# A hybrid decoder step: a ring of six weight slots, earlier first keys and pages, and conditioning blocks moved to the output stage

## The edit

The ring has six slots. Slots 0 to 3 take the conditioning blocks; slot 5 is for `w_in` in twelve blocks of 1 MB, which alternate between its halves; slot 4 holds the queries, keys and values of the attention, which had buffers of their own, until the last request is done. A request's pages go by halves to slots 0, 1, 2, 3 and 5 in turn. The pages of the first request stand in the list between the `w_in` blocks 4 to 6; the first window has moved to an area that is free when the states of the scans have been written out, and half of the second request's pages follow it. The expert weights go round all six slots. Of layer 1's conditioning blocks, eight instead of four are computed in layer 0's output stage, and the other four stand behind chunks 0 to 3 of layer 1's projection. The pages of a request wait until the same half of the request before has landed.

Core of the diff (the renaming of semaphores and the moving of small buffers are left out):

```diff
-RING = 4
+RING = 6
+SCAN_SLOT = 2
+HALF_SLOTS = (0, 1, 2, 3, 5)
+IN_SLOT = 5
...
+        att = ring[4]
+        qA_, qC_, kP_ = att[:, 0:640], att[:, 640:1280], att[:, 1280:2304]
+        vA_, vC_, kS_ = att[:, 2304:3072], att[:, 3072:3840], att[:, 3840:4096]
...
+        FIRST_MODS = (4, 8)
...
-            if j >= 4:
-                return 2 + n % 2, late_rows[:, n % 2, :], PS[:, 6, (j - 4) * 36:(j - 4) * 36 + 36]
+            late = j - FIRST_MODS[r]
+            if late >= 0:
+                return 2 + n % 2, late_rows[:, n % 2, :], PS[:, 6, 36 * late:36 * late + 36]
...
+        def late_mods(l, c):
+
+            first, chunks = 12 * l + FIRST_MODS[l], (7, 4)[l]
+            if c >= chunks:
+                return ()
+            return range(first + c, 12 * l + 12 if c == chunks - 1 else first + c + 1)
 
         def ring3(s, a):
             return v3(ring[s], 0, a, 4096 // a)
 
-
-        cvo = big[:, 8876:9388]
+        def in_block(i):
+            return v3(ring[IN_SLOT], 2048 * (i % 2), 8, 256)
+
+        def page_slot(b, x):
+            return HALF_SLOTS[(2 * b + x) % len(HALF_SLOTS)]
...
-            window = [big[:, 5376 * i:5376 * i + 5376] for i in range(2)]
+            window = [big[:, 6400:11776], big[:, 0:5376]]
...
-        STREAM = [("w_in", 0), ("w_ada", 4), ("w_ada", 5), ("w_in", 1), ("w_ada", 6), ("w_ada", 7), ("w_ada", 8), ("w_ada", 9),
-                  ("w_in", 2), ("w_ada", 10), ("w_ada", 11), ("w_in", 3), ("w_in", 4), ("w_in", 5)]
+        STREAM = [("w_in", 0), ("w_in", 1), ("w_ada", 4), ("w_ada", 5), ("w_ada", 6), ("w_ada", 7), ("w_ada", 8), ("w_in", 2),
+                  ("w_ada", 9), ("w_ada", 10), ("w_in", 3), ("w_ada", 11), ("w_in", 4), ("pages", 0), ("w_in", 5), ("pages", 1),
+                  *(("w_in", i) for i in range(6, 12))]
+        def stream(l):
+            return [(kind, j) for kind, j in STREAM if kind != "w_ada" or j >= FIRST_MODS[l]]
+
         order = []
         for l in range(DEPTH):
             if l == 0:
                 order += [("w_ada", 0, j, j, sem["mod_rows_mm"], j + 1) for j in range(4)]
-            for kind, j in STREAM:
+            for kind, j in stream(l):
                 if kind == "w_in":
-                    order.append(("w_in", l, j, j % 2, sem["proj_mm"], 32 * l + 4 * j + 4))
+                    order.append(("w_in", l, j, IN_SLOT, sem["proj_mm"], 32 * l + 2 * j + 2))
+                elif kind == "w_ada":
+                    order.append(("w_ada", l, j, j % 4, sem["mod_rows_mm"], 12 * l + j + 1))
                 else:
-                    order.append(("w_ada", l, j, 2 + j % 2, sem["mod_rows_mm"], 12 * l + j + 1))
-            order += [("pages", l, b, 2 * (b % 2) + x, sem["c_rows_mm"], DB * l + b + 1) for b in range(DB) for x in range(2)]
-            order += [("w_out", l, j, j, sem["proj_mm"], 32 * l + 28 + 4 * j) for j in range(2)]
+                    order.append(("pages", l, j, page_slot(0, j), sem["c_rows_mm"], DB * l + 1))
+            order += [("pages", l, 2 * b + x, page_slot(b, x), sem["c_rows_mm"], DB * l + b + 1) for b in range(1, DB) for x in range(2)]
+            order.append(("att", l, 0, 4, sem["unit_out_mm"], DB * l + DB))
+            order += [("w_out", l, j, j + 1, sem["proj_mm"], 32 * l + 28 + 4 * j) for j in range(2)]
             if l == 0:
-                order += [("w_ada", 1, j, (j + 2) % RING, sem["mod_rows_mm"], 13 + j) for j in range(4)]
+                order += [("w_ada", 1, j, slot, sem["mod_rows_mm"], 13 + j) for j, slot in enumerate((3, 5, 0, 4, 1, 2, 3, 5))]
             order += [("moe", l, q, q % RING, used, 6 * NE * l + q // 2 * 4) for q in range(3 * NE)]
-        prior, fill = [], {}
-        last_in, fills = [None] * RING, [0] * RING
+        ROUNDS = 3 * GE // RING
+        place_of, prior, fill = {}, [], {}
+        last_in, fills = [[None, None] for _ in range(RING)], [[0, 0] for _ in range(RING)]
         for n, (kind, l, j, slot, _, _) in enumerate(order):
-            prior.append(last_in[slot])
-            last_in[slot] = n
-            if kind != "pages":
-                fills[slot] += 1
-                fill[kind, l, j] = (slot, fills[slot])
+            place_of[kind, l, j] = n
+            halves = (j % 2,) if kind == "w_in" else (0, 1)
+            before = [last_in[slot][h] for h in halves if last_in[slot][h] is not None]
+            prior.append(max(before) if before else None)
+            for h in halves:
+                last_in[slot][h] = n
+                if kind not in ("pages", "att"):
+                    fills[slot][h] += 1
+            fill[kind, l, j] = (slot, fills[slot][halves[0]])
...
+            def load_in(l, i):
+
+                n = place_of["w_in", l, i]
+                if prior[n] is not None:
+                    sp.wait_ge(*freed(n, i % 2))
+                sp.dma_start(in_block(i), w_in[l, i]).then_inc((ring_half, ring_full)[i % 2][IN_SLOT], 16)
...
-            def load_page(l, b, j, page):
-
-                src = pool_kv[l, bass.ds(page, 1)].rearrange("a p n -> p (a n)")
-                sp.dma_start(seq.pages[b % 2][:, j, :], src).then_inc(pages_full[b % 2], 16)
-
-            def load_pages(l, b, numbers, half):
-
-                sp.wait_ge(*freed(blocks[0]))
-                blocks[0] += 1
-                for j in range(8 * half, 8 * half + 8):
-                    load_page(l, b, j, numbers[j])
+            def load_pages(l, b, numbers, x):
+
+                n = place_of["pages", l, 2 * b + x]
+                if prior[n] is not None:
+                    sp.wait_ge(*freed(n))
+                if l or b:
+                    sp.wait_ge(pages_full[x], 16 * (PAGES // 2) * (DB * l + b))
+                for j in range(PAGES // 2):
+                    src = pool_kv[l, bass.ds(numbers[PAGES // 2 * x + j], 1)].rearrange("a p n -> p (a n)")
+                    sp.dma_start(ring3(page_slot(b, x), PAGES // 2)[:, j, :], src).then_inc(pages_full[x], 16)
...
                 if b == 0:
+                    sp.wait_ge(sem["states_landed"], l * STATES + STATES)
+                elif b == 1:
                     sp.wait_ge(sem["tok_mm"], 5 * l + 5)
                     sp.wait_ge(sem["mixed"], l + 1)
-                elif b == 1:
-                    sp.wait_ge(outputs, l * OUTS + OUTS)
...
-                        load(w_ada[0, j])
-                for kind, j in STREAM:
-                    load((w_in if kind == "w_in" else w_ada)[l, j])
-                sp.wait_ge(ids_full, 17)
-                numbers = page_numbers(0)
-                load_pages(l, 0, numbers, 0)
+                        load("w_ada", 0, j, w_ada[0, j])
+                for kind, j in stream(l):
+                    if kind == "w_in":
+                        load_in(l, j)
+                    elif kind == "w_ada":
+                        load("w_ada", l, j, w_ada[l, j])
+                    else:
+                        if j == 0:
+                            sp.wait_ge(ids_full, 17)
+                            numbers = page_numbers(0)
+                        load_pages(l, 0, numbers, j)
                 load_window(l, 0)
-                load_pages(l, 0, numbers, 1)
-                for b in range(1, DB):
+                numbers = page_numbers(1)
+                load_pages(l, 1, numbers, 0)
+                load_window(l, 1)
+                load_pages(l, 1, numbers, 1)
+                for b in range(2, DB):
                     numbers = page_numbers(b)
+                    load_pages(l, b, numbers, 0)
                     load_window(l, b)
-                    load_pages(l, b, numbers, 0)
                     load_pages(l, b, numbers, 1)
-                load(w_out[l, 0])
-                load(w_out[l, 1])
+                for j in range(2):
+                    load("w_out", l, j, w_out[l, j])
                 if l == 0:
-                    for j in range(4):
-                        load(w_ada[1, j])
+                    for j in range(3):
+                        load("w_ada", 1, j, w_ada[1, j])
+                sp.wait_ge(outputs, l * OUTS + OUTS)
+                sp.wait_ge(late_outputs, 64 * l + 64)
+                if l == 0:
+                    for j in range(3, 8):
+                        load("w_ada", 1, j, w_ada[1, j])
...
-                    j, m = divmod(c, 4)
+                    j, m = divmod(c, 2)
                     if m == 0:
-                        full(*fill["w_in", l, j])
+                        slot, count = fill["w_in", l, j]
+                        pe.wait_ge((ring_half, ring_full)[j % 2][slot], count * 16)
                     if c >= 2:
                         pe.wait_ge(sem["proj_ev"], 32 * l + c - 1)
                     for k in range(KT8):
-                        i = mm(PS[:, c % 2, 0:T], ring3(j % 2, 8)[:, k, m * 128:(m + 1) * 128], mT[:, k, :],
+                        i = mm(PS[:, c % 2, 0:T], in_block(j)[:, k, m * 128:(m + 1) * 128], mT[:, k, :],
                                start=(k == 0), stop=(k == 7))
```

(151 more changed lines are left out.)

18 lines of the change are left out of this document (4 added, 14 removed).

## What the kernel has to compute

```python
def block(x, c, pos, p, cache):
    mod = (jax.nn.silu(c) @ p['w_ada'] + p['b_ada'])[:, None, :]
    shift1, scale1, gate1, shift2, scale2, gate2 = jnp.split(mod, 6, axis=-1)
    h = rmsnorm(x, p['g_norm1']) * (1.0 + scale1) + shift1
    mixed, new_state = token_mixing(h, pos, p, cache)
    x = x + gate1 * mixed
    h = rmsnorm(x, p['g_norm2']) * (1.0 + scale2) + shift2
    x = x + gate2 * hier_moe(h, p['w_router_grp'], p['b_router_grp'], p['w_router_exp'], p['b_router_exp'],
                             p['w_exp_gate'], p['w_exp_up'], p['w_exp_down'])
    return x, new_state
```

## Where the time went without the edit

| | |
|---|---|
| median of 3 runs | 1896.25 us (1892.4 to 1901.37) |
| the profiled execution's own time, and its span | 1894.19 us, 1892.4 us |
| TensorE busy | 1702.2 us, 90% of the span |
| VectorE, ScalarE busy | 525.0 us, 376.8 us |
| bytes moved | 609.67 MB, mean 322 GB/s |
| chain that ended last | TensorE 68%, DMA 20%, VectorE 6% |

### Profiler output for the unedited kernel

The page is one execution under the profiler, slowest core; times in us unless marked ns, Lnnn a source line. Parts: engine busy times, 40 slices in busy tenths (PEclk is TensorE's granted clock), DMA queues, the critical chain, the costliest instruction groups (busy, mean ns, idle before and its releaser), DMA issues.

```text
span 1892.4 us, 22162 instructions
## 1 busy us (share of the span) xinstructions
PE 1702.2 (90%) x9062; PEld 831.2 (44%) x9062; DVE 525.0 (28%) x1171; ACT 376.8 (20%) x705; POOL 36.5 (2%) x61
## 2 busy tenths in 40 slices
PE   5999878898999999999899996888998999999986
PEld 2567544464333333333246774444643333333322
DVE  1344456623001001010144445664310010100112
ACT  2221134413111110111032112542111110111011
POOL 1000200000000000000000011000000000000000
PEclk9999888999999999999999997997999999999999
DMA  9921399935899999999967137994449999999993
GB/s 382 385 98 62 122 397 377 367 152 232 354 419 422 422 420 421 415 422 421 413 230 276 46 108 282 384 390 174 174 183 421 421 421 421 421 422 416 421 421 149
DMA packets 112047, 609.67 MB, mean 322 GB/s; under 512 B 13252, under 2 KB 15557, under 8 KB 50243
## 3 DMA queue, kind: packets, MB, share of 16 engines
q1 hardware_dynamic: 108690, 595.77, 78.4%
q0 software_dynamic: 3248, 12.38, 1.9%
HBM read 602.29 MB, written 5.81 MB: 321 GB/s over the span
## 4 chain that ended last, share of the span: by engine, by line
PE 68%; DMA 20%; DVE 6%; SPq 2%; issue 2%; ACT 2%; DVEq 0%; POOL 0%; ACTq 0%
PE PS L1089 24%; PE PS L630 11%; DMA ring<-in_w_gate 11%; DMA ring<-in_w_down 5%; PE PS L984 4%; PE PS L1061 3%; PE PS L558 3%; PE PS L1045 3%; DMA ring<-in_pool_kv 2%; PE PS L589 2%; PE PS L1070 2%; DMA ring<-in_w_up 2%; PE PS L859 2%; PE PS L962 2%; PE PS L1053 1%
## 5 line engine op out<-in xcount | busy, mean ns | idle before, releaser
L1089 PE MATMUL PS<-ring,big 128*64 128x512 f32 x3072 | 690.6, 599 | 59.0 <-DMA ring<-in_w_gate 31.9
L1089 PEld LDWEIGHTS PS<-ring,big 128*64 128x64 f32 x3072 | 221.9, 137 | 491.1 <-issue 485.6
L1233 ACT ACTIVATE big<-PS 128x512 f32<-128x512 f32 (+8 forms) x228 | 153.1, 680 | 824.9 <-PE PS L1089 351.6
L630 PE MATMUL PS<-mT,ring 128*128 128x320 f32 x768 | 220.1, 442 | 0.0
L630 PEld LDWEIGHTS PS<-mT,ring 128*128 128x128 f32 x768 | 145.6, 193 | 60.7 <-issue 6.0
L1576 DVE TENSOR_TENSOR big<-big,PS 128x320 f32<-128x320 f32 (+3 forms) x92 | 49.9, 548 | 422.5 <-PE PS L1089 364.6
L2072 DVE COPY mT<-PS 128x512 f32<-128x512 f32 x16 | 11.1, 692 | 238.3 <-PE PS L1061 238.3
L984 PE MATMUL PS<-mT,ring 128*128 128x320 f32 x256 | 72.9, 441 | 1.0 <-ACTq L408 1.0
L558 PE MATMUL PS<-cst,big 128*128 128x128 f32 (+4 forms) x432 | 70.9, 292 | 1.0 <-ACT big L1233 1.0
L558 PEld LDWEIGHTS PS<-cst,big 128*128 128x128 f32 (+4 forms) x432 | 50.1, 147 | 47.3 <-issue 42.2
L589 PE MATMUL PS<-ring,cT 128*32 128x512 f32 x384 | 48.6, 627 | 20.5 <-DMA ring<-in_w_ada 15.6
(11 more groups left out here) (300 smaller groups left out, 1393.4 us busy)
## 6 DMA issues: line engine op xcount, KB each, us to landing
ring<-in_w_gate SPq DMA_DIRECT2D x128, 1024.0 KB, 13.6
ring<-in_w_up SPq DMA_DIRECT2D x128, 1024.0 KB, 13.4
ring<-in_w_down SPq DMA_DIRECT2D x128, 1024.0 KB, 11.0
ring<-in_pool_kv SPq DMA_DIRECT2D x256, 256.0 KB, 7.0
ring<-in_w_ada SPq DMA_DIRECT2D x48, 1024.0 KB, 8.6
big<-in_windows SPq DMA_DIRECT2D x16, 2432.0 KB, 12.1
ring<-in_w_in SPq DMA_DIRECT2D x24, 1024.0 KB, 8.6
ring<-in_w_out SPq DMA_DIRECT2D x8, 1024.0 KB, 8.8
```

The costliest lines, as they stand in the source:

```text
L630: i = mm(PS[:, c % 2, 0:T], ring3(j % 2, 8)[:, k, m * 128:(m + 1) * 128], mT[:, k, :], start=(k == 0), stop=(k == 7))
L1089: i = mm(PS[SLOTS * x:SLOTS * x + SLOTS, out_bank + half, :], stationary(k, x), w, start=(k == 0), stop=(k == steps - 1))
L1233: return nc.scalar.activation(out, in_, ACT.Copy)
```

## A guess before measuring

Bounds: page wait, then the engine chain in the requests; transfers in the experts; TensorE in layer 1's projection. Terms 15 + 17 + 8 + 10 + 11 - 5 + 3 = 59 us, 1837 from 1896, range 1815 to 1864.

## Measured

Run time went down by 1.4%.

The kernel after takes 1870.83 us (median; 1865.13 to 1873.55) against 1894.83 us: 0.9864 of the time before, with a 95% interval of 0.9827 to 0.9901. (One more run of the kernel before is in this median than in the 1896.25 us of the page before.) That is 24 us less, clear of the noise, but under the 2% from which a change counts as faster; 59 us were forecast, and the time lies above the range.

What follows compares the result with a forecast made beforehand.

Steps and rivals of the forecast that it cites:

- layer 1's projection: Layer 1's input projection: four conditioning blocks moved out, at 2.84 us each, make it 11 us shorter.
- The moved blocks: Layer 0's output stage: it takes the moved work, partly in TensorE's waits, at 5 us back.
- The requests: Sample-request stages: early pages gain an estimated 15 us in layer 0 and 17 us in layer 1.
- the first request's wait for its pages: Start of the request stages: waits of 10.3 us (layer 0) and 11.1 us (layer 1) go.
- later waits: Request stages: some later page waits also go, counted within the 15 and 17 us.
- requests follow each other at about 17 us: Request stages: the chain through all engines, 17.3 us a request, is left and sets the stage's end.
- The ring: Expert stages: six slots instead of four save 8 us in layer 0 and 10 us in layer 1.
- the forecast's mechanism: Expert stages: about 4 MB more weights are there at the start, 10 us at 412 and 399 GB/s.
- The separate slot for the input weights: Layer 0's conditioning stretch in the projection: a separate slot may give 3 us.
- The way in which the forecast could have failed: Input-weight halves: 5 us open at each of some 20 refills adds 100 us, 1937 us total; slower 0.04.

## Afterwards

### Why the prediction was wrong

**The main cause: layer 1's projection, forecast 11 us shorter, became 14.5 us longer.** The forecast took four conditioning blocks off TensorE's path there, at 2.84 us each. The arithmetic is right (with the blocks put back, the way from the first chunk to chunk 8 took 66.1 us, with the blocks moved and the list of transfers in order 54.4). The failed step is the silent one behind it, that the blocks that stay would still be there in time. All weights are issued by one engine in the order of one list. In layer 0 blocks 4 to 8 stand ahead of the third input block, which waits for chunk 1. For layer 1 the change only drops blocks 4 to 7 from the list; of the blocks still needed, one is left ahead, and the block for chunk 1 is behind an entry that waits for chunk 1. So its 2 MB start when TensorE already wants them: 9.93 us of idle time, and 9.75 more for the same reason at chunk 3. With the four blocks moved ahead in that list, and nothing else changed, both idle times were gone and the kernel took 1851.07 us instead of 1870.83, which lies inside the forecast's range of 1815 to 1864. Of the 34 us by which the forecast missed, 20 are this; the rest lies in layer 0's output stage and in the requests.

The wait sits on the issuing engine and not on bandwidth: the DMA engines were busy 0.33 of that stretch. Nor was it a wait for slots: with the list in order, SyncE issued all four blocks at that point within 4.2 us. The Trainium skill says the same of the mechanism (DMA: Bandwidth & Descriptors, "Anatomy of one DMA", a section on transfers that GpSimd issues): the DMA engines do not wait on semaphores, a wait happens on the issuing sequencer before dispatch. The trace agrees for SyncE, which issued nothing for 38.7 us and then, 0.04 us after the chunk's end, the next transfer:

```profile
SPq L509 <- PE PS L674: 62.3, 2, 38.7
```

(SyncE's waits after, 930 to 1010 us: in total, times, longest.)

**The moved blocks were to cost 5 us in layer 0's output stage; they cost 9.0.** I counted on TensorE's waits to hide half. With the blocks put back the stage took 69.4 us again, to the tenth, and the two profiles show where the cost lies. One of the four more blocks stands ahead of the router's product, where TensorE otherwise waited 2.08 us; with it, the way to the end of that product was even 1.0 us shorter (51.7 against 52.7). First the kernel after, then the one with the blocks put back:

```profile
419.11 4.50 PE L1042 MATMUL PS<-mT,par 128*36 128x320 f32 x16
```

```profile
416.71 6.16 PE L1042 MATMUL PS<-mT,par 128*36 128x320 f32 x16 [2.08 <-ACT mT L1273]
```

The other three stand between that product and the experts, where the four blocks of before already filled the waits, and this way became 10.0 us longer (26.7 against 16.7). So the move pays 9.0 us for some 11.7, and even with the list in order no gain in the total shows: 1851.07 us with the move, 1850.35 without.

**The requests were to gain 15 and 17 us; they gained 11.4 and 7.7.** The forecast took the first request's wait for its pages, 10.3 and 11.1 us on the chain that ended last, as gain in full, and added 5 to 6 us for later waits. Those first waits are gone, but 10 us of wait at the end of a chain are not 10 us of gain. Before, TensorE's first product of the stage, the window's scores, came 13.7 us after the last chunk (12.28 of them a wait for the window), and the first product with pages (L859) 5 us later:

```profile
239.57 2.36 PE L846 MATMUL PS<-big 128*32 128x320 f32 x16 [12.28 <-DMA big<-in_windows]
...
244.62 1.92 PE L859 MATMUL PS<-ring,big 128*32 128x512 f32 x16 [0.29 <-DMA ring<-in_pool_kv]
```

After, the window's scores come 7.6 us behind the last chunk:

```profile
226.94 0.23 PEld L887 LDWEIGHTS PS<-big 128*32 128x32 f32 x8 [6.40 <-issue]
226.97 2.36 PE L887 MATMUL PS<-big 128*32 128x320 f32 x16 [6.17 <-DVE big L1919]
```

VectorE lays out the queries in that time. It starts only when all engines have met (L423), and GpSimd, which issues the outputs, came last:

```profile
223.65 0.91 DVE L1912 MEMSET big<- 128x1024 f32 x1 [2.38 <-POOLq L423]
```

So some 6 us were won at the start, not 10.3 and 11.1: the first product with pages comes 12.5 us after the last chunk instead of 18.7, in layer 1 13.4 instead of 19.0. Behind that, requests follow each other at about 17 us in both kernels where the clock is full (after, page scores at 250.87, 267.82, 284.77 and 301.73 us), as the forecast said, and the later waits that I had counted on were small: in layer 1, before, TensorE waited 5.3 us for pages in all, at most 1.6 at a time.

Much of the rest goes with the granted clock. Over the two request stages it was 0.86 and 0.87 before, and 0.92 and 0.85 after (busy time by stretch; the last three columns are granted clock, DMA share and GB/s; first before, then after):

```profile
234.00:390.00 156.00, 125.60 (x1249) 68.24 (x1250) 92.14 (x197) 64.27 (x144) 0.00 (x0) 0.86 0.97 360
1154.00:1314.00 160.00, 124.20 (x1248) 66.68 (x1248) 91.96 (x197) 64.43 (x144) 0.00 (x0) 0.87 0.93 350
```

```profile
219.00:372.00 153.00, 121.85 (x1263) 65.62 (x1262) 96.56 (x210) 66.73 (x149) 2.58 (x4) 0.92 0.96 355
1141.00:1301.00 160.00, 130.47 (x1262) 70.47 (x1261) 96.60 (x210) 66.74 (x149) 2.56 (x4) 0.85 0.89 330
```

So part of layer 0's 11.4 us is the clock and not the pages. With the blocks put back, layer 1's stage ran at 0.92 and took 153.0 us instead of 159.5:

```profile
1125.00:1278.00 153.00, 121.20 (x1260) 65.07 (x1259) 96.51 (x210) 66.47 (x149) 2.56 (x4) 0.92 0.92 344
```

In the changed kernel and its three variants the stage took 152.5 to 154.4 us where the clock was 0.90 to 0.92, and 157.9 to 159.5 us where it was 0.85 to 0.87. At like clock the gain is then, by estimate, 6 us in layer 0 (163.9 before, 157.9 with the experts on four slots, where the clock was 0.87) and 8 in layer 1 (167.2 and 159.5). What brings that clock down in one execution and not in another stays open.

**The ring was right in size.** Two more slots, 4 MB more at the start of a stage that ends with its bytes, were put at 8 and 10 us. The expert stretches became 11.3 and 10.8 us shorter, and with their weights on four slots alone they were 6.5 and 9.8 us longer again. In layer 1 that is the forecast's mechanism: 12 transfers of 1 MB had landed when the stage began, against 8 before and 8 with four slots. In layer 0 the slots account for only 3 to 6.5 of the 11.3 us (510.2 us with four slots, against 503.7, 506.2 and 507.4 in the three kernels with six); what gave the rest was not tested. The separate slot for the input weights, put at 3 us, goes with 6.2 us less in layer 0's projection, and no run tests it alone. The way in which the forecast could have failed, 5 us open at each refill of an input half, did not happen: over all 48 chunks TensorE had no idle time before a chunk (the 0.0 behind the second bar), and chunks without a block follow each other at 4.37 us (17.47 us for four).

```profile
L674 PE MATMUL PS<-mT,ring 128*128 128x320 f32 x768 | 220.4, 443 | 0.0
```

### What to carry to other kernels

When work is moved out of a stage, check the list that feeds the stage, not only the engine that does the work: an entry that waits for step n must not stand ahead of anything that step n needs. Where many transfers share one issuing engine, read its timeline for stretches in which it issues nothing although buffers are free. And before a wait is booked as a gain, look at what else has to be ready at the same point; the gain is only the part of the wait that sticks out over that. Compare the granted clock of a stage, too, before its difference between two kernels is booked as the change's: here it was worth 6 us of 160.

### What was not expected of the hardware

Each of the two waits cost more than itself. Behind each wait of nearly 10 us the next block took 3.64 us instead of 1.92, and the granted clock over the 14 us around them was 0.63 and 0.62, a mix of the full level (2.4 GHz) and the half (1.2 GHz), to which it fell during the idle time; the first to the fifth chunk gave back 24.1 us when 19.7 us of waits went.

```profile
966.00:980.00 14.00, 4.40 (x23) 1.52 (x23) 0.00 (x0) 1.03 (x4) 0.00 (x0) 0.63 0.92 375
993.00:1007.00 14.00, 5.30 (x24) 2.41 (x25) 0.00 (x0) 1.60 (x5) 0.00 (x0) 0.62 0.55 225
```

(Busy time by stretch, kernel after; the last three columns are granted clock, DMA share and GB/s.) The Trainium skill (TensorE: Matmul & The Clock Gate, Part 1) gives these two levels and lets the engine's recent activity decide between them. With an engine idle before both falls, the trace agrees; the pair of stretches below, busy 13.96 and 14.00 of 14 us, it does not tell apart.

The clock also fell where the profile shows TensorE without idle time, before the fall and in it. In the same series of small products of mixer D's scan (8, 64 and 128 columns) it stayed at 1.00 in the kernel after and was 0.62 in the one with the list in another order (1.00 at its start, 0.50 from 1049 to 1061 us), and the way through them to the second chunk behind them took 21.2 us instead of 15.3:

```profile
1064.00:1078.00 14.00, 13.96 (x137) 11.46 (x137) 5.19 (x6) 0.91 (x3) 0.00 (x0) 1.00 0.21 76
```

```profile
1045.00:1059.00 14.00, 14.00 (x116) 11.91 (x116) 1.19 (x1) 0.44 (x1) 0.00 (x0) 0.62 0.21 76
```

(Busy time by stretch, the kernel after and then the one with the other order.) A share of busy time of 1.00 does not show it; the granted clock beside it does. Stretches with the same work differ by some 6 us between the profiled executions of these kernels for this reason, so that a term of that size is not read from one profile alone.
